# A gated DeltaNet layer on eight cores: ScalarE writes the convolution's last tap from PSUM, and the keys' decay becomes the scale of v_new

## The chip, the cores and the metric

The kernel runs on the eight NeuronCores of one Trainium2 chip. Every core holds its own 128 of the 1,024 prompt tokens, but computes the keys, values and the recurrent state over all tokens before them by itself; there is no exchange between cores. The metric is the device time in microseconds of the slowest core; the kernel before has a median of 914.64 us over three runs (914.61 to 921.76).

## The reference

One layer of a hybrid decoder, for a prompt of 1,024 tokens and for eight single tokens. After an RMSNorm one projection gives the queries, keys and values of a dilated attention and those of a gated DeltaNet. What matters here is the DeltaNet branch: a causal convolution of width four over each channel of q, k and v, then SiLU, then the recurrence by chunks.

```python
xc = jnp.concatenate([buf.astype(x.dtype), x], axis=1)
y = xc[:, 0:L] * w[0]
for j in range(1, CONV_W):
    y = y + xc[:, j:j + L] * w[j]
return jax.nn.silu(y), xc[:, -(CONV_W - 1):]
...
v_new = u_c - w_c @ S
o_c = (q_c * jnp.exp(gc_c)[..., None]) @ S + attn_c @ v_new
g_last = gc_c[..., -1]
S = (S * jnp.exp(g_last)[..., None, None]
     + jnp.einsum('bhck,bhcv->bhkv', k_c * jnp.exp(g_last[..., None] - gc_c)[..., None], v_new))
```

The last tap, `w[3]`, multiplies the row itself; the other three multiply the rows before it. In the state's update a row of `k` times its decay meets the same row of `v_new`, so the decay, one number per row, may stand at either of the two.

## The kernel before

The kernel has two programs, one behind the other: the first makes projections, convolutions and the DeltaNet recurrence and then the keys and values of the attention, up to about 583 us; the second has the attention, the gates, the output projections and the feed-forward part. The change touches the first alone.

Its order is a table of steps. A step is one k of a projection: three matmuls of 342 columns (`w_lo` by `hT_hi`, `w_hi` by `hT_lo`, `w_hi` by `hT_hi`). A head has 50 steps: 24 for k, in three cuts of 342 tokens, 24 for v in three cuts, two for q. Each engine walks through the same steps in the same order and does what is its own at each; semaphores order the engines against one another, so an instruction that waits holds up everything behind it on its engine.

The work behind a head's projection is laid at fixed distances from it, in "turns". Step `50 (h + 1) + t` is time `t` of head `h`: at `t` of 0 to 6 ScalarE takes the SiLU of k, v and q (it loads another table for it and the old one afterwards); at 6 TensorE turns k to tokens and ScalarE copies it out as `k_tok` and squares it (the sums are `k_ss`); at 10 VectorE makes the columns `col` and the products `vb`; from 14 on come the decays, the Gram matrices, a small solve of 16 x 16 blocks (between two DMA round trips through `base_scr`), and the inverses `u_inv`. From `t` = 84 on a chain of eight chunks, six steps each, carries the state: TensorE multiplies keys by `state` (L474), VectorE makes `neg_r` of it (L867), TensorE multiplies `u_inv` by that (L487), ScalarE copies `v_new` out of PSUM (L670), TensorE multiplies `k_tok` by `v_new` (L496), VectorE makes the next `state` (L880; for the first chunk a copy, L877). So in the steps of one head's projection also run the early turn of the head before it and the chain of the two heads before that.

The convolution: ScalarE copies each finished cut from PSUM to `raw` (L599; for q to `q_raw`). VectorE then makes, in pieces of 324, 348 and 352 tokens, four taps for k and v each: a TENSOR_SCALAR for the first (L771) and three SCALAR_TENSOR_TENSOR that add to it (L774), one per step; and four taps of 128 tokens for q.

The projection's weights arrive in 32 bits; ScalarE rounds them to `w_hi` (L544) and GpSimd takes the difference to `w_lo` (L675), once per split, two splits a head. GpSimd's other work in these steps is the product of `k_tok` by the keys' decay, `cold` (L978), once a head.

Of the kernel before, what the change touches and what calls it, by code (L numbers as in the profile page):

```python
# [19 lines left out]
ALU = mybir.AluOpType  # L20
# [30 lines left out]

PIECES = (0, 324, 672, L)
H = 50
RING_A, RING_C = 4, 9
# [55 lines left out]
def build(nc, a, o):  # L110
# [22 lines left out]
    with ctx:  # L133
# [22 lines left out]
        def bank(n, first=0, width=512):  # L156
# [39 lines left out]
        T = {n: sig(n, per) for n, per in dict(  # L196
            k_turned=2, k_tok=2, k_ss=1, k_ln=1, k_cols=1, k_exp=1, k_dec=1, v_turned=2, vb=2, rows=3,
            bounded=3, e_exp=3, gram=2, n_made=2, solve=29, t_ev=1, w16=1, w16_ev=1, x16=1, t16=1,
# [38 lines left out]
        neg_r = sb(pa, "neg_r", [P, P])  # L237
        v_new = sb(pa, "v_new", [P, P])
        q_s = sb(pa, "q_s", [P, P])
# [225 lines left out]
        def pe_chain(pe, h, t):  # L465

            c, n = divmod(t - C_FIRST, C_STEP)
            if t < C_FIRST or c >= NC:
                return
            kc = kT[:, h % 4, P * c:P * c + P]  # L470
            if n == 0:
                if c:
                    wait(pe, C["state"], h, c)
                    nc.tensor.matmul(bank(6, 0, P), kc, state[c % 2][:], start=True, stop=True).then_inc(C["ks"].sem, 1)  # L474
                if c == NC - 1:
                    wait(pe, silu, h, 3)
                    if h:
                        wait(pe, C["o_made"], h - 1, 1)
                    nc.tensor.matmul(bank(7, P, P), qT[:, h], state[c % 2][:], start=True, stop=True)
                    nc.tensor.matmul(bank(7, 2 * P, P), kc, qT[:, h], start=True, stop=True).then_inc(C["q_mm"].sem, 1)  # L480
            if n == 2:
                wait(pe, T["u_done"], h, 1)
                if c:
                    wait(pe, C["neg_r"], h, c)
                elif h:
                    wait(pe, C["o_made"], h - 1, 1)
                nc.tensor.matmul(bank(6, P, P), u_inv[h % 2][:, c], neg_r[:] if c else vb[h % 3][:, 0],  # L487
                                 start=True, stop=True).then_inc(C["v_mm"].sem, 1)
            if n == 4:
                wait(pe, C["v_new"], h, c + 1)  # L490
                wait(pe, T["k_dec"], h, 1)
                if c == 0 and h:
                    wait(pe, C["state"], h - 1, NC)
                if c == NC - 1:
                    wait(pe, C["att"], h, 1)
                nc.tensor.matmul(bank(7, 0, P), k_tok[h % 3][:, c], v_new[:], start=True, stop=True).then_inc(C["s_mm"].sem, 1)  # L496
                if c == NC - 1:
                    nc.tensor.matmul(bank(6, 2 * P, P), att_T[:], v_new[:], start=True, stop=True).then_inc(C["o_mm"].sem, 1)

# [70 lines left out]
        def act_proj(act, step):  # L570
# [9 lines left out]
            if cut.kind in "kv":  # L580
                tile = 2 * cut.index + (cut.kind == "v")
                if cut.part == 0 and tile:
                    act.wait_ge(taps, 12 * tile)
                if cut.part == 2:
                    nc.scalar.activation(tails[:, HB * (1 + (cut.kind == "v")) + cut.index],
                                         bank(b, L - 3 - 2 * CUT, 4), ACT.Copy)
                dst, width = raw[:, 3 + CUT * cut.part:3 + CUT * cut.part + CUT], CUT
            elif cut.kind == "q":
                if cut.index:
                    act.wait_ge(qtaps, 4 * cut.index)  # L590
                nc.scalar.activation(tails[:, cut.index], bank(b, QW - 5, 4), ACT.Copy)
                dst, width = q_raw[:], QW
            else:
# [7 lines left out]
        def act_delta(act, h, t):  # L601
            if T_SILU <= t < T_SILU + 4:
                n, half = divmod(t - T_SILU, 2)
                x = (vT[:] if n else kT[:, h % 4])[:, L // 2 * half:L // 2 * half + L // 2]
                act.wait_ge(taps, 12 * (2 * h + n + 1))
                last = nc.scalar.activation(x, x, ACT.Silu)
                if half:
                    last.then_inc(silu.sem, 1)
            if t == T_SILU + 6:
                act.wait_ge(qtaps, 4 * (h + 1))  # L610
                nc.scalar.activation(qT[:, h], qT[:, h], ACT.Silu).then_inc(silu.sem, 1)
# [45 lines left out]
        def act_chain(act, h, t):  # L657
# [8 lines left out]
            if n == 2:  # L666
                wait(act, C["v_mm"], h, c + 1)
                if c == 0 and h:
                    wait(act, C["o_mm"], h - 1, 1)
                nc.scalar.activation(v_new[:], bank(6, P, P), ACT.Copy, scale=-1.0 if c else 1.0).then_inc(C["v_new"].sem, 1)  # L670

# [82 lines left out]
        def dve_proj(v, step):  # L754
            for cut, piece, j in conv_at.get(step, ()):
                if cut.kind == "q":
                    n, sm, done, ch, src, dst = 0, qtaps, 4 * cut.index, cut.index, q_raw[:, 1 + j:1 + j + P], qT[:, cut.index]
                else:
                    n, sm = int(cut.kind == "v"), taps
                    done, ch = 12 * (2 * cut.index + n) + 4 * piece, HB * (1 + n) + cut.index  # L760
                    first, end = PIECES[piece:piece + 2]
# [3 lines left out]
                if j == 0:  # L765
                    v.wait_ge(cut_ev, cut.no + (1 if cut.kind == "q" else piece - 1))
                    if cut.kind == "k" and cut.index >= 4:
                        wait(v, C["s_mm"], cut.index - 4, NC)
                    if cut.kind == "v" and cut.index:
                        wait(v, T["v_turned"], cut.index - 1, 2)  # L770
                    nc.vector.tensor_scalar(dst, src, wj, None, ALU.mult).then_inc(sm, 1)  # L771
                else:
                    v.wait_ge(sm, done + j)
                    nc.vector.scalar_tensor_tensor(dst, src, wj, dst, ALU.mult, ALU.add).then_inc(sm, 1)  # L774

# [83 lines left out]
        def dve_chain(v, h, t):  # L859
# [13 lines left out]
            if n == 4:  # L873
# [4 lines left out]
                else:  # L878
                    wait(v, C["state"], h, c)
                    nc.vector.scalar_tensor_tensor(new, state[c % 2][:], eg_end[:, h, c:c + 1], bank(7, 0, P),  # L880
                                                   ALU.mult, ALU.add).then_inc(C["state"].sem, 1)
                if c == NC - 1:
# [91 lines left out]

        def pool_delta(pool, h, t):
            if t == T_ROWS:
                wait(pool, T["k_exp"], h, 1)
                nc.gpsimd.tensor_tensor(k_tok[h % 3][:], k_tok[h % 3][:],  # L978
                                        cold[:, h, 1].unsqueeze(2).to_broadcast([P, NC, P]), ALU.mult).then_inc(T["k_dec"].sem, 1)

        u_clear, x_lns = sem("u_clear"), sem("x_lns")
# [9 lines left out]
        for cut in cuts:  # L991
# [3 lines left out]
            if cut.kind == "q" or cut.kind in "kv" and cut.part == 2:  # L995

                starts = {"k": (last - 15, last - 6, last + 3), "v": (last - 8, last - 4, last + 1), "q": (last + 3,)}[cut.kind]
                for piece, first in enumerate(starts):
                    for j in range(4):
                        conv_at.setdefault(first + j, []).append((cut, piece, j))  # L1000
# [5 lines left out]
        with nc.Block() as block:  # L1006
# [65 lines left out]
            def _(pool):  # L1072
                pool_start(pool)
                for step in range(steps):
                    for n in split_at.get(step, ()):
                        low_weights(nc.gpsimd, pool, n)
                    for h, t in turns(step):
                        pool_delta(pool, h, t)

                for x in start_sems:  # L1080
# [851 lines left out]
```

## Time and profile before

| | |
|---|---|
| median of three runs, slowest core | 914.64 us |
| profiled execution, span of its slowest core (core 0) | 900.2 us |
| spans of the eight cores | 881.8 to 900.2 us |
| TensorE matmul busy | 776.8 us (86%) |
| VectorE busy | 383.9 us (43%) |
| ScalarE busy | 267.6 us (30%) |
| GpSimd busy | 116.6 us (13%) |

The span runs from the first to the last instruction of the core; the time of a run also holds what lies around it, and the median stands 14.4 us above the profiled span. The busy shares are means over both programs; the stretches below tell them apart. PE is TensorE, PEld its weight loads, DVE VectorE, ACT ScalarE, POOL GpSimd, SP the engine that issues DMAs; L771 is line 771 of the kernel.

### The profile page before, as it was taken

The numbers are of one execution on the slowest core, as the hardware profiler recorded it, in microseconds if no ns is written. First come the engines' busy times: TensorE is split into PE (matmuls) and PEld (weight loads), VectorE is DVE, ScalarE is ACT, GpSimd is POOL, SyncE is SP. The second block draws the span as 40 slices with busy tenths as digits, with TensorE's granted clock in tenths as the row PEclk, the third lists the DMA queues.
The fourth block names the chain that finished last, engine by engine and source line by source line (L and its number), as shares of the span: only waits on it lengthen the run. The fifth ranks groups of instructions, "written<-read, shape, count | busy, mean of one in ns | idle before, by whom it ended". The sixth has DMA issues, their size and how long they took to land. (4 is left out here: it accounts for less than half of the span.)

```text
span 900.2 us, 14490 instructions; the slowest of 8 cores (881.8 to 900.2 us)
## 1 busy us (share of the span) xinstructions
PE 776.8 (86%) x5780; PEld 732.8 (81%) x5780; DVE 383.9 (43%) x959; ACT 267.6 (30%) x671; POOL 116.6 (13%) x53
## 2 busy tenths in 40 slices
PE   0669977999899999999997999597999497999996
PEld 0258877899898989898897999597877497899996
DVE  1836558676767686767551210014433021100001
ACT  2433434262525244252521231132432302100002
POOL 1422021110101111111111221203210000000000
PEclk9979988999999999999998999799998889899999
DMA  8453311111111111112344369699953987588880
GB/s 148 86 97 120 134 46 54 35 48 31 54 30 54 31 53 29 31 28 56 103 85 76 114 117 99 172 281 310 311 185 40 56 259 233 163 297 289 290 294 25
DMA packets 64284, 111.68 MB, mean 124 GB/s; under 512 B 29237, under 2 KB 41653, under 8 KB 63413
## 3 DMA queue, kind: packets, MB, share of 16 engines
q1 hardware_dynamic: 63354, 108.80, 46.6%
q10 hardware_dynamic: 864, 1.97, 0.6%
q8 instruction: 46, 0.75, 0.4%
q14 instruction: 20, 0.16, 0.1%
HBM read 100.10 MB, written 15.35 MB: 128 GB/s over the span
## 5 line engine op out<-in xcount | busy, mean ns | idle before, releaser
L292 PE MATMUL ps<-hT_hi,w_lo 128*128 128x342 f32 (+3 forms) x576 | 207.5, 360 | 11.6 <-POOL w_lo L675 11.6
L293 PE MATMUL ps<-hT_lo,w_hi 128*128 128x342 f32 (+3 forms) x576 | 186.7, 324 | 0.0
L294 PE MATMUL ps<-hT_hi,w_hi 128*128 128x342 f32 (+3 forms) x576 | 186.1, 323 | 0.0
L292 PEld LDWEIGHTS ps<-hT_hi,w_lo 128*128 128x128 f32 x576 | 113.7, 197 | 13.9 <-issue 7.1
L675 POOL TENSOR_TENSOR w_lo<-ring_a,w_hi 128x1024 fp32r<-128x1024 f32 x27 | 64.2, 2378 | 418.8 <-ACT w_hi L544 418.8
L293 PEld LDWEIGHTS ps<-hT_lo,w_hi 128*128 128x128 f32 x576 | 113.7, 197 | 0.2 <-issue 0.2
L294 PEld LDWEIGHTS ps<-hT_hi,w_hi 128*128 128x128 f32 x576 | 112.7, 196 | 0.0
L670 ACT ACTIVATE v_new<-ps 128x128 f32<-128x128 f32 x64 | 17.4, 272 | 102.7 <-PE ps L487 102.7
L774 DVE SCALAR_TENSOR_TENSOR vT<-raw,convw,vT 128x324 f32<-128x324 f32 (+2 forms) x72 | 43.3, 602 | 1.9
L774 DVE SCALAR_TENSOR_TENSOR kT<-raw,convw,kT 128x324 f32<-128x324 f32 (+2 forms) x72 | 41.9, 582 | 1.1
L1565 PE MATMUL ps<-h,kT 128*128 128x130 f32 x320 | 38.3, 278 | 0.0
L1663 DVE TENSOR_TENSOR act_T<-ps,up 128x130 f32<-128x130 f32 x22 | 6.5, 293 | 73.7 <-PE ps L1565 73.7
L1565 PE MATMUL ps<-h,ring_c 128*128 128x130 f32 x304 | 36.1, 279 | 2.1 <-DVE h L1586 2.1
L1565 PEld LDWEIGHTS ps<-h,kT 128*128 128x128 f32 x320 | 37.5, 194 | 0.0
L1565 PEld LDWEIGHTS ps<-h,ring_c 128*128 128x128 f32 x304 | 35.3, 193 | 2.4 <-DVE h L1586 2.3
L312 PE MATMUL ps<-kT,ones 128*128 128x342 f32 x6 | 4.5, 852 | 36.8 <-POOL kT L685 27.9
L312 PEld LDWEIGHTS ps<-kT,ones 128*128 128x128 f32 x6 | 1.5, 309 | 38.0 <-issue 21.6
L474 PE MATMUL ps<-state,kT 128*128 128x128 f32 x112 | 23.2, 289 | 10.5 <-DVE state L880 9.8
L544 ACT ACTIVATE w_hi<-ring_a 128x1024 fp32r<-128x1024 f32 x28 | 29.4, 1048 | 9.9 <-DMA ring_a<-in_w 9.9
L487 PE MATMUL ps<-neg_r,u_inv 128*128 128x128 f32 x112 | 22.6, 284 | 11.1 <-DVE neg_r L867 11.1
L436 PE MATMUL ps<-t_inv,n_T 128*128 128x64 f32 x256 | 30.4, 272 | 0.1
L474 PEld LDWEIGHTS ps<-state,kT 128*128 128x128 f32 x112 | 18.8, 191 | 14.4 <-DVE state L880 14.4
(310 smaller groups left out, 1420.8 us busy)
## 6 DMA issues: line engine op xcount, KB each, us to landing
kT<-in_w SPq DMA_DIRECT2D x49, 512.0 KB, 5.2
ring_c<-in_w SPq DMA_DIRECT2D x48, 512.0 KB, 5.3
ring_a<-in_w SPq DMA_DIRECT2D x40, 512.0 KB, 4.4
vT<-in_w SPq DMA_DIRECT2D x13, 512.0 KB, 4.9
bias_scr<-bias_row SPq DMA_DIRECT2D x1, 4602.0 KB
x_buf<-in_x SPq DMA_DIRECT2D x3, 1368.0 KB, 16.9
K_scr<-stage SPq DMA_DIRECT2D x6, 171.0 KB, 3.4
out_K<-stage SPq DMA_DIRECT2D x6, 171.0 KB, 4.5
```

The costliest lines, as they stand in the source:

```text
L292: nc.tensor.matmul(out, w_l, x_h, start=start, stop=False)
L293: nc.tensor.matmul(out, w_h, x_l, start=False, stop=False)
L294: return nc.tensor.matmul(out, w_h, x_h, start=False, stop=stop)
L436: last = nc.tensor.matmul(bank(5, 64 * c, 64), n_T[:, c], t_even[:, c, :, 0], start=True, stop=True)
L474: nc.tensor.matmul(bank(6, 0, P), kc, state[c % 2][:], start=True, stop=True).then_inc(C["ks"].sem, 1)
L487: nc.tensor.matmul(bank(6, P, P), u_inv[h % 2][:, c], neg_r[:] if c else vb[h % 3][:, 0], start=True, stop=True).then_inc(C["v_mm"].sem, 1)
L544: nc.scalar.activation(w_hi[n % 2][:], ring(split_ring[n])[0], ACT.Copy).then_inc(w_hi_done, 1)
L670: nc.scalar.activation(v_new[:], bank(6, P, P), ACT.Copy, scale=-1.0 if c else 1.0).then_inc(C["v_new"].sem, 1)
L675: engine.tensor_tensor(w_lo[n % 2][:], ring(split_ring[n])[0], w_hi[n % 2][:].bitcast(FP), ALU.subtract).then_inc(w_lo_done, 1)
L774: nc.vector.scalar_tensor_tensor(dst, src, wj, dst, ALU.mult, ALU.add).then_inc(sm, 1)
L1565: last = nc.tensor.matmul(out, ring(r)[0][:, j], x, start=start and i == 0, stop=stop and i == len(rhs) - 1)
L1663: nc.vector.tensor_tensor(act_T[:, n], bank(4 + n % 3, 0, OWN), up[:, n % 4], ALU.mult).then_inc(B["act_made"], 1)
```

## The change

Two edits. First, when ScalarE copies a finished cut to `raw`, it now first writes the same cut, times the convolution's last weight, from PSUM into the destination of the convolution (`kT`, `vT` or `qT`). VectorE then adds the other three taps, all SCALAR_TENSOR_TENSOR, so each piece has three instructions instead of four. The waits for the destination to be free move with it, from VectorE to ScalarE. Second, the product of `k_tok` and the decay on GpSimd goes; ScalarE's copy of `v_new` gets the decay as its scale, from a column of `cold`, instead of a constant, and is called `v_dec`. The state's update subtracts instead of adding. In the last chunk, where `v_new` itself is needed for the output, ScalarE makes a second copy, into `neg_r`, with a constant scale.

The edits, without the tile and semaphore declarations:

```diff
@@ -50,6 +50,8 @@
 PIECES = (0, 324, 672, L)
+QTAPS = 3
+TAPS = QTAPS * (len(PIECES) - 1)
 H = 50
...
@@ -488,14 +491,13 @@
                 wait(pe, C["v_new"], h, c + 1)
-                wait(pe, T["k_dec"], h, 1)
                 if c == 0 and h:
                     wait(pe, C["state"], h - 1, NC)
                 if c == NC - 1:
                     wait(pe, C["att"], h, 1)
-                nc.tensor.matmul(bank(7, 0, P), k_tok[h % 3][:, c], v_new[:], start=True, stop=True).then_inc(C["s_mm"].sem, 1)
+                nc.tensor.matmul(bank(7, 0, P), k_tok[h % 3][:, c], v_dec[:], start=True, stop=True).then_inc(C["s_mm"].sem, 1)
                 if c == NC - 1:
-                    nc.tensor.matmul(bank(6, 2 * P, P), att_T[:], v_new[:], start=True, stop=True).then_inc(C["o_mm"].sem, 1)
+                    nc.tensor.matmul(bank(6, 2 * P, P), att_T[:], neg_r[:], start=True, stop=True).then_inc(C["o_mm"].sem, 1)
 
...
@@ -579,16 +581,26 @@
                 tile = 2 * cut.index + (cut.kind == "v")
-                if cut.part == 0 and tile:
-                    act.wait_ge(taps, 12 * tile)
+                if cut.part == 0:
+                    if tile:
+                        act.wait_ge(taps, TAPS * tile)
+                    if cut.kind == "k" and cut.index >= 4:
+                        wait(act, C["s_mm"], cut.index - 4, NC)
+                    if cut.kind == "v" and cut.index:
+                        wait(act, T["v_turned"], cut.index - 1, 2)
                 if cut.part == 2:
                     nc.scalar.activation(tails[:, HB * (1 + (cut.kind == "v")) + cut.index],
                                          bank(b, L - 3 - 2 * CUT, 4), ACT.Copy)
                 dst, width = raw[:, 3 + CUT * cut.part:3 + CUT * cut.part + CUT], CUT
+                first, end = CUT * cut.part, min(CUT * cut.part + CUT, L)
+                ch = HB * (1 + (cut.kind == "v")) + cut.index
+                nc.scalar.activation((vT[:] if cut.kind == "v" else kT[:, cut.index % 4])[:, first:end],
+                                     bank(b, 0, end - first), ACT.Copy, scale=convw[:, ch, 3:4])
             elif cut.kind == "q":
                 if cut.index:
-                    act.wait_ge(qtaps, 4 * cut.index)
+                    act.wait_ge(qtaps, QTAPS * cut.index)
                 nc.scalar.activation(tails[:, cut.index], bank(b, QW - 5, 4), ACT.Copy)
+                nc.scalar.activation(qT[:, cut.index], bank(b, 4, P), ACT.Copy, scale=convw[:, cut.index, 3:4])
                 dst, width = q_raw[:], QW
...
@@ -602,12 +614,12 @@
                 x = (vT[:] if n else kT[:, h % 4])[:, L // 2 * half:L // 2 * half + L // 2]
-                act.wait_ge(taps, 12 * (2 * h + n + 1))
+                act.wait_ge(taps, TAPS * (2 * h + n + 1))
                 last = nc.scalar.activation(x, x, ACT.Silu)
                 if half:
                     last.then_inc(silu.sem, 1)
             if t == T_SILU + 6:
-                act.wait_ge(qtaps, 4 * (h + 1))
+                act.wait_ge(qtaps, QTAPS * (h + 1))
                 nc.scalar.activation(qT[:, h], qT[:, h], ACT.Silu).then_inc(silu.sem, 1)
...
@@ -667,7 +679,12 @@
                     wait(act, C["o_mm"], h - 1, 1)
-                nc.scalar.activation(v_new[:], bank(6, P, P), ACT.Copy, scale=-1.0 if c else 1.0).then_inc(C["v_new"].sem, 1)
+                if c == 0:
+                    wait(act, T["k_exp"], h, 1)
+                last = nc.scalar.activation(v_dec[:], bank(6, P, P), ACT.Copy, scale=cold[:, h, 1, c:c + 1])
+                if c == NC - 1:
+                    last = nc.scalar.activation(neg_r[:], bank(6, P, P), ACT.Copy, scale=-1.0)
+                last.then_inc(C["v_new"].sem, 1)
 
...
@@ -754,24 +771,19 @@
                 if cut.kind == "q":
-                    n, sm, done, ch, src, dst = 0, qtaps, 4 * cut.index, cut.index, q_raw[:, 1 + j:1 + j + P], qT[:, cut.index]
+                    n, sm, done, ch, src, dst = 0, qtaps, QTAPS * cut.index, cut.index, q_raw[:, 1 + j:1 + j + P], qT[:, cut.index]
                 else:
                     n, sm = int(cut.kind == "v"), taps
-                    done, ch = 12 * (2 * cut.index + n) + 4 * piece, HB * (1 + n) + cut.index
+                    done, ch = TAPS * (2 * cut.index + n) + QTAPS * piece, HB * (1 + n) + cut.index
                     first, end = PIECES[piece:piece + 2]
                     src = raw[:, first + j:end + j]
                     dst = (vT[:] if n else kT[:, cut.index % 4])[:, first:end]
                 wj = convw[:, ch, j:j + 1]
                 if j == 0:
                     v.wait_ge(cut_ev, cut.no + (1 if cut.kind == "q" else piece - 1))
-                    if cut.kind == "k" and cut.index >= 4:
-                        wait(v, C["s_mm"], cut.index - 4, NC)
-                    if cut.kind == "v" and cut.index:
-                        wait(v, T["v_turned"], cut.index - 1, 2)
-                    nc.vector.tensor_scalar(dst, src, wj, None, ALU.mult).then_inc(sm, 1)
                 else:
                     v.wait_ge(sm, done + j)
-                    nc.vector.scalar_tensor_tensor(dst, src, wj, dst, ALU.mult, ALU.add).then_inc(sm, 1)
+                nc.vector.scalar_tensor_tensor(dst, src, wj, dst, ALU.mult, ALU.add).then_inc(sm, 1)
 
...
@@ -878,7 +890,7 @@
                     nc.vector.scalar_tensor_tensor(new, state[c % 2][:], eg_end[:, h, c:c + 1], bank(7, 0, P),
-                                                   ALU.mult, ALU.add).then_inc(C["state"].sem, 1)
+                                                   ALU.mult, ALU.subtract).then_inc(C["state"].sem, 1)
                 if c == NC - 1:
...
@@ -972,12 +984,6 @@
 
-        def pool_delta(pool, h, t):
-            if t == T_ROWS:
-                wait(pool, T["k_exp"], h, 1)
-                nc.gpsimd.tensor_tensor(k_tok[h % 3][:], k_tok[h % 3][:],
-                                        cold[:, h, 1].unsqueeze(2).to_broadcast([P, NC, P]), ALU.mult).then_inc(T["k_dec"].sem, 1)
-
         u_clear, x_lns = sem("u_clear"), sem("x_lns")
...
@@ -996,7 +1002,7 @@
                 for piece, first in enumerate(starts):
-                    for j in range(4):
+                    for j in range(QTAPS):
                         conv_at.setdefault(first + j, []).append((cut, piece, j))
```

On VectorE around the first chunk of a head's chain, the rows from the first `state` copy of a head on; before:

```order
L877 COPY state<-ps 128x128
L771 TENSOR_SCALAR vT<-raw,convw 128x324
L774 SCALAR_TENSOR_TENSOR vT<-raw,convw,vT 128x324
L867 SCALAR_TENSOR_TENSOR neg_r<-ps,cold,vb 128x128
L774 SCALAR_TENSOR_TENSOR vT<-raw,convw,vT 128x324 x2
L771 TENSOR_SCALAR vT<-raw,convw 128x348
```

and of the change (L889 is the copy, L786 the taps, L879 `neg_r`):

```order
L889 COPY state<-ps 128x128
L786 SCALAR_TENSOR_TENSOR vT<-raw,convw,vT 128x324 x2
L879 SCALAR_TENSOR_TENSOR neg_r<-ps,cold,vb 128x128
L786 SCALAR_TENSOR_TENSOR vT<-raw,convw,vT 128x324
L786 SCALAR_TENSOR_TENSOR vT<-raw,convw,vT 128x348 x2
```

Two taps stand between the copy and `neg_r` before and after; the TENSOR_SCALAR has become a SCALAR_TENSOR_TENSOR, and behind `neg_r` one tap is gone.

On ScalarE from the q cut of a head on, through the SiLUs to the squares of the keys; before:

```order
L599 ACTIVATE q_raw<-ps 128x134
L606 ACT_TABLE_LOAD
L606 ACTIVATE kT<-kT 128x512 x2
L606 ACTIVATE vT<-vT 128x512 x2
L670 ACTIVATE v_new<-ps 128x128
L611 ACTIVATE qT<-qT 128x128
L612 ACT_TABLE_LOAD
L620 ACTIVATE k_tok<-ps 128x512 x2
L599 ACTIVATE raw<-ps 128x342
L626 ACTIVATE n_T,k_ss<-k_tok 128x128 x8
```

and of the change:

```order
L603 ACTIVATE qT<-ps,convw 128x128
L611 ACTIVATE q_raw<-ps 128x134
L618 ACT_TABLE_LOAD
L618 ACTIVATE kT<-kT 128x512 x2
L618 ACTIVATE vT<-vT 128x512 x2
L684 ACTIVATE v_dec<-ps,cold 128x128
L623 ACTIVATE qT<-qT 128x128
L624 ACT_TABLE_LOAD
L632 ACTIVATE k_tok<-ps 128x512 x2
L597 ACTIVATE kT<-ps,convw 128x342
L611 ACTIVATE raw<-ps 128x342
L638 ACTIVATE n_T,k_ss<-k_tok 128x128 x8
```

Two copies are new in this run, that of q ahead of `q_raw` and that of the next head's first k cut ahead of `raw`, and `v_new` has become `v_dec` with its scale read from `cold`.

On VectorE behind the columns of a head; before:

```order
L783 SCALAR_TENSOR_TENSOR col<-k_ss,gend 128x8
L790 TENSOR_TENSOR vb<-ps,beta 128x512
L774 SCALAR_TENSOR_TENSOR kT<-raw,convw,kT 128x324
L790 TENSOR_TENSOR vb<-ps,beta 128x512
L880 SCALAR_TENSOR_TENSOR state<-state,eg_end,ps 128x128
```

and of the change:

```order
L795 SCALAR_TENSOR_TENSOR col<-k_ss,gend 128x8
L802 TENSOR_TENSOR vb<-ps,beta 128x512 x2
L892 SCALAR_TENSOR_TENSOR state<-state,eg_end,ps 128x128
L879 SCALAR_TENSOR_TENSOR neg_r<-ps,cold,vb 128x128
L811 SCALAR_TENSOR_TENSOR n_T<-ps,col,mask 128x128 x8
```

The tap between the two `vb` is gone, since the piece's third tap is its last and stands one step earlier.

## Rows read from the trace of the kernel before

**Rows 1.** Stretch 180 to 480, core 0: busy us (x instructions) of PE, PEld, DVE, ACT, POOL; PEclk; DMA share; GB/s

```profile
180.00:480.00 300.00, 283.77 (x2177) 272.65 (x2177) 205.18 (x564) 118.89 (x333) 39.61 (x19) 1.00 0.19 49
```

**Rows 2.** Waits of TensorE, 60 to 560: waiter <- waited for: us, times, longest

```profile
PE ps L487 <- DVE neg_r L867: 11.1, 11, 1.6
```

**Rows 3.** Timeline of TensorE: start, us, what [idle before <- releaser]

```profile
144.89 1.94 PE L401 MATMUL ps<-ident,vT 128*128 128x128 f32 x8 [5.37 <-ACT k_tok L620]
...
179.37 0.46 PE L487 MATMUL ps<-neg_r,u_inv 128*128 128x128 f32 x2 [1.65 <-DVE neg_r L867]
...
241.98 0.46 PE L487 MATMUL ps<-neg_r,u_inv 128*128 128x128 f32 x2 [0.26 <-DVE neg_r L867]
...
246.14 0.49 PE L474 MATMUL ps<-state,kT 128*128 128x128 f32 x2 [0.75 <-DVE state L880]
...
426.60 0.46 PE L487 MATMUL ps<-neg_r,u_inv 128*128 128x128 f32 x2 [1.64 <-DVE neg_r L867]
```

**Rows 4.** Timeline of VectorE around step 40 of the fourth head's projection

```profile
225.33 2.50 DVE L771 TENSOR_SCALAR vT<-raw,convw 128x324 f32<-128x324 f32 x1
227.87 0.56 DVE L774 SCALAR_TENSOR_TENSOR vT<-raw,convw,vT 128x324 f32<-128x324 f32 x1
228.34 0.34 DVE L867 SCALAR_TENSOR_TENSOR neg_r<-ps,cold,vb 128x128 f32<-128x128 f32 x1
```

**Rows 5.** Timeline of GpSimd at three places

```profile
87.00 2.40 POOL L675 TENSOR_TENSOR w_lo<-ring_a,w_hi 128x1024 fp32r<-128x1024 f32 x1 [14.62 <-ACT w_hi L544]
...
118.31 1.99 POOL L978 TENSOR_TENSOR k_tok<-k_tok,cold 128x1024 f32<-128x1024 f32 x1
...
225.27 2.38 POOL L675 TENSOR_TENSOR w_lo<-ring_a,w_hi 128x1024 fp32r<-128x1024 f32 x1 [25.08 <-ACT w_hi L544]
```

**Rows 6.** Timeline of VectorE at the first two of these places

```profile
86.43 3.91 DVE L774 SCALAR_TENSOR_TENSOR vT<-raw,convw,vT 128x324 f32<-128x324 f32 x3
...
119.07 1.61 DVE L774 SCALAR_TENSOR_TENSOR kT<-raw,convw,kT 128x348 f32<-128x348 f32 x1
```

**Rows 7.** Timeline of ScalarE behind the fourth head's q cut

```profile
234.19 0.17 ACT L591 ACTIVATE tails<-ps 128x4 f32<-128x4 f32 x1 [0.64 <-PE ps L363]
...
240.68 0.47 ACT L599 ACTIVATE raw<-ps 128x342 f32<-128x342 f32 x1
...
243.36 0.27 ACT L670 ACTIVATE v_new<-ps 128x128 f32<-128x128 f32 x1
243.51 0.30 ACT L631 ACTIVATE k_ss<-k_ss,eps 128x8 f32<-128x8 f32 x1
```

**Rows 8.** ScalarE by line: busy us, mean ns of one, idle before, releaser

```profile
L670 ACT ACTIVATE v_new<-ps 128x128 f32<-128x128 f32 x64 | 17.4, 272 | 102.7 <-PE ps L487 102.7
...
L665 ACT ACTIVATE q_s<-ps,eg_own 128x128 f32<-128x128 f32 x8 | 2.9, 368 | 19.4 <-PE ps L480 19.4
```

**Rows 9.** Timeline of VectorE behind the fourth head's q cut, at its columns

```profile
244.69 0.54 DVE L774 SCALAR_TENSOR_TENSOR kT<-raw,convw,kT 128x324 f32<-128x324 f32 x1
245.15 0.68 DVE L790 TENSOR_TENSOR vb<-ps,beta 128x512 f32<-128x512 f32 x1
```

**Rows 10.** Timelines of VectorE and ScalarE at the start-up wait

```profile
134.66 0.36 DVE L771 TENSOR_SCALAR vT<-raw,convw 128x324 f32<-128x324 f32 x1
...
141.17 1.15 ACT L606 ACTIVATE vT<-vT 128x512 f32<-128x512 f32 x2 [4.87 <-DVE vT L774]
```

**Rows 11.** Core 0's stretch; then TensorE's timeline and a stretch of cores 7 and 2

```profile
142.50:149.30 6.80, 4.41 (x18) 4.44 (x19) 3.69 (x9) 6.33 (x24) 0.00 (x0) 0.50 0.32 120
...
483.77 0.49 PE L474 MATMUL ps<-state,kT 128*128 128x128 f32 x2 [2.29 <-DVE state L880]
483.80:490.60 6.80, 6.80 (x49) 6.80 (x50) 1.40 (x4) 1.95 (x4) 2.17 (x1) 1.00 0.92 162
...
486.43 0.80 PE L474 MATMUL ps<-state,kT 128*128 128x128 f32 x2 [2.49 <-DVE state L880]
486.00:489.40 3.40, 2.97 (x12) 2.97 (x13) 0.73 (x3) 0.10 (x1) 0.00 (x0) 0.50 0.93 155
```

More of the change, by code:

```diff
@@ L196, in build @@
         T = {n: sig(n, per) for n, per in dict(
-            k_turned=2, k_tok=2, k_ss=1, k_ln=1, k_cols=1, k_exp=1, k_dec=1, v_turned=2, vb=2, rows=3,
+            k_turned=2, k_tok=2, k_ss=1, k_ln=1, k_cols=1, k_exp=1, v_turned=2, vb=2, rows=3,
             bounded=3, e_exp=3, gram=2, n_made=2, solve=29, t_ev=1, w16=1, w16_ev=1, x16=1, t16=1,
@@ L237, in build @@
         neg_r = sb(pa, "neg_r", [P, P])
-        v_new = sb(pa, "v_new", [P, P])
+        v_dec = sb(pa, "v_dec", [P, P])
         q_s = sb(pa, "q_s", [P, P])
@@ L1076, in _ @@
                         low_weights(nc.gpsimd, pool, n)
-                    for h, t in turns(step):
-                        pool_delta(pool, h, t)
                 for x in start_sems:
```

## The prediction

> **What bounds the kernel now.** I read the stretches first. From 180 to 480 us TensorE is busy 283.8 of 300 us at full clock, VectorE 205 and ScalarE 119 [rows 1]: TensorE sets the pace, and the other engines matter only where TensorE stops for them. All that the change touches lies in the program that ends near 583 us. So the second view is the list of TensorE's waits in that program [rows 2]; its longest line is 11.1 us, eleven times, for `neg_r` from VectorE. The timeline of TensorE then shows where they fall in one head, and every head's projection from the third to the eighth repeats it [rows 3]: 1.64 us before the matmul of L487, in step 40 of 50, six times from 179.37 to 426.60; 0.26 us before L487 at 241.98, five times; 0.75 us before L474 at 246.14, where VectorE's `state` is awaited, five times, and a shorter sixth behind the last head's q cut. The single wait of 5.37 us at 144.89 is the start-up's.
>
> **Wait 1, step 40.** The obvious culprit is the first tap of the piece `vT[0:324]`. It should take 0.4 us and takes 2.50, from 225.33 to 227.83; the second tap runs behind it, and then `neg_r` starts at 228.34 [rows 4]. The reason is GpSimd: its product `w_lo` runs from 225.27 to 227.65 [rows 5], and the tap ends 0.18 us behind it. This tap, a TENSOR_SCALAR, is just what the change takes off VectorE. But the order shows that a SCALAR_TENSOR_TENSOR over the same 324 columns now stands in its place, between the `state` copy and `neg_r`, where there were two operations before and are two afterwards. So the question is whether that form is held up by GpSimd too. It is: the one of L774 that starts at 119.07, during the GpSimd product of 118.31 to 120.30, takes 1.61 us, and three that run across the `w_lo` of 87.00 take 3.91 [rows 5, 6], where one takes 0.54 alone [rows 9]. It ends 0.38 us behind GpSimd's end, 0.2 later than the TENSOR_SCALAR did. The new scale of `v_new` from a column moves `w_hi` on ScalarE, and with it `w_lo`, by up to 0.10 us (0.368 less 0.272 [rows 8]). If VectorE then comes first, the second tap is held instead of the first, with the same end. So wait 1 does not go; it grows by 0.17 to 0.30 us. I take 0.25: six times, **+1.5 us**.
>
> The Trainium skill, SBUF — State Buffer, "Who interferes with whom", says the same: a VectorE instruction with two SBUF inputs contends with a GpSimd instruction that reads SBUF, and the second to issue is blocked in full. [...]
>
> **Waits 2 and 3, ScalarE's run after the q cut.** From the q cut (234.19) ScalarE works without a pause until `k_ss` at 243.51, then VectorE makes `col`, two `vb` products with a tap between, and `state`, and TensorE waits for `state` [rows 3, 7, 9]. This run is the real path there, and the change puts work into it: the scaled copy of the q cut, and that of the next head's first k cut, ahead of the `raw` copy. Operations here overlap by some 0.12 us: the `v_new` of 243.36 takes 0.27, and the next starts 0.15 behind it; `raw` takes 0.47, so it moves the next by 0.35 [rows 7]. A copy with its scale in a column takes 0.368 where one with a constant takes 0.272 [rows 8]. So the q copy costs 0.15 to 0.25 us, the k copy 0.35 to 0.45, and the two copies of `v_dec` in this run 0 to 0.10 each: together 0.50 to 0.90. The low ends hold if the column's price is hidden by the overlap. I take the high ones, as these spacings follow the durations. Given back is the fourth tap between the two `vb`: 245.15 less 244.69, 0.46 us [rows 9]. Net +0.04 to +0.44 a head; I take 0.40. The 0.26 us before L487 grow too, since the k tap on VectorE now waits for a later copy, but TensorE would have waited at L474 anyway, so they are not added. Five heads make +2.0; in the eighth, without a next k cut and without the tap, +0.15 to +0.45 for the q copy and `v_dec`, taken as 0.45. **+2.45 us.**
>
> The Trainium skill, ScalarE: Activation LUTs, "What ACT_TABLE_LOAD costs", puts a column operand at about 93 ns more per activation, near the 96 ns of the rows; if the spacing pays it too, the higher ends hold.
>
> **The start-up wait.** At 144.89 TensorE has waited 5.37 us for `k_tok`, because ScalarE could not begin `Silu(vT)` before 141.17, when VectorE was through with the v taps that it had begun at 134.66 [rows 3, 10]. Here VectorE is the path, and here the change does help. The GpSimd product of the keys' decay is gone, so the tap of 119.07 is 1.0 us shorter; the tap ahead of it, under `w_lo`, ends 0.2 later. That brings the products behind them, the DMA round trip and the solve forward by some 0.85. Between 134.66 and 141.17 three TENSOR_SCALARs of about 0.42 go (1.26), and the q tap gives 0.3. Together 2.4 us. The lower bound is 1.3 (the DMA comes back no sooner), the upper 2.6. **-2.4 us**; the wait shrinks to about 3.0 us. If the granted clock then no longer falls to one half, as it did from 142.50 to 149.30 with 4.41 us of work in it [rows 11], up to half of that, 2.2 us, comes back too; I don't count on it.
>
> **What is free.** VectorE's other lost taps: it waits for TensorE there. GpSimd's product of the keys: TensorE first needs it some 70 steps later, and no wait for it is among TensorE's. The remaining scaled copies (k and v cuts) fall where ScalarE pauses for TensorE; without that cover each would cost 0.45. The second copy of the last chunk, 0.15 us, has two steps before L496 needs it. ScalarE's new waits at the first cut of k and v (the keys four heads back, the turned v of the last head) are for matmuls 25 and 21 steps older; `raw`, `u_inv` and `v_dec` queue behind them. SP's queue is unchanged.
>
> **Sum.** +1.5 + 2.45 - 2.4 = **+1.5 us**, on the profiled core's span of 900.2. The median of the three runs, 914.64, lies 14.4 above that span, and I put the difference on the median: **916.0**. From the ends: 6 x 0.17 + 5 x 0.04 + 0.15 - 2.6 - 2.2 = -3.4, so 911; 6 x 0.30 + 5 x 0.44 + 0.45 - 1.3 = +3.2, so 918. The later part waits for DMAs that land somewhat differently in every build, say 2 us either way: 909 to 920.
>
> **Rivals.**
> 1. *The new first tap is not held by GpSimd.* Then VectorE starts `neg_r` near 226.4, when its input is there, and the six waits of 1.64 go, 9.8 us; with +2.45 and -2.4 about **905**, a little less if L487's pitch recovers too. [...] Against it: both L774 that met a GpSimd product were held. Chance 0.09, nearly all of it beyond 1%.
> 2. *The clock falls in every head* (the other side). Wait 1 is 1.64 us now, at full clock. On core 7 a wait of 2.29 us passes without a fall; on core 2 one of 2.49 is followed by 3.4 us at half clock [rows 11]. If wait 1 reached about 2.5 (0.6 more than I expect), TensorE would lose 1.7 us more per head: 6 x (0.85 + 1.7) + 0.05 = 15, so **930**. It decides at some 0.85 us of growth; my upper bound is 0.30. Chance 0.05.
> 3. *ScalarE costs more than its spacings*: the column operand or the order of two reads of one bank delays the run by another 0.8 us a head. Then five times 0.8 more, **920 to 922**, still within 1%. Chance 0.08.
> 4. *VectorE's relief is worth more*: the start-up wait vanishes with its half clock, and ScalarE pays the low ends: **909 to 911**. Chance 0.08.
>
> My forecast has 0.70. Measured against each other, these kernels can be told apart at about 1%, 9 us: below 905.5 is faster, above 923.8 slower. Faster 0.08 (most of rival 1), slower 0.06, within 1% 0.86. The range of 909 to 921 leaves out rivals 1 and 2 and little else.
>
> **What would show it.** In the changed profile: (a) the first tap of `vT[0:324]` in each head at 2.7 us and a TensorE wait of 1.8 to 1.95 us before the `neg_r` matmul; if that tap takes 0.55 and the wait is gone, rival 1 holds. (b) The period of a head up from 49.45 us (179.37 to 426.60 is five heads [rows 3]) to about 50.1. (c) ScalarE's run from the q cut to `k_ss` longer by 0.5 to 0.9 us, and the `state` wait, measured from the q cut, ending 0.4 later. (d) The start-up wait near 3 us. (e) The granted clock 1.00 from 180 to 480; any fall there is rival 2. I am wrong if the head's period falls below 49.2 or rises above 50.6.

## The result, and the profile after

The changed kernel takes **926.28 us** (median of six runs, 917.42 to 931.46) where the kernel before takes 914.92 (median of six, 914.03 to 927.25): ratio **1.0153**, 95% interval 1.0095 to 1.0210, so it is slower by some 1 to 2%. The forecast was 916.0, its range ended at 921.0. The ratio counts undisturbed runs alone, so it is not the quotient of the two medians, and in the profiled run, of 917.42 us, cores 0 to 3 had a lower clock in the second program (0.83 to 0.86 from 590 to 890 us, cores 4 to 7 0.91 to 0.95), so only the first program is read here, on core 0 as before.

The page of the changed kernel, which is of core 1, its slowest; groups of instructions (busy us, mean ns of one, idle before, releaser):

```profile
L692 POOL TENSOR_TENSOR w_lo<-ring_a,w_hi 128x1024 fp32r<-128x1024 f32 x27 | 64.4, 2384 | 442.7 <-ACT w_hi L546 442.7
L684 ACT ACTIVATE v_dec<-ps,cold 128x128 f32<-128x128 f32 x64 | 23.4, 365 | 95.4 <-PE ps L490 95.4
L490 PE MATMUL ps<-neg_r,u_inv 128*128 128x128 f32 x112 | 22.7, 284 | 15.7 <-DVE neg_r L879 15.7
```

The copy with its scale in a column takes 365 ns where that with a constant took 272 [rows 8], and TensorE's waits for `neg_r` sum to 15.7 us, on core 0 too, where core 0 before had 11.1 [rows 2].

The timeline of step 40 in the fourth head's projection, VectorE, GpSimd and TensorE, answers rows 3 to 5:

```profile
227.17 3.35 DVE L786 SCALAR_TENSOR_TENSOR vT<-raw,convw,vT 128x324 f32<-128x324 f32 x2
230.44 0.35 DVE L879 SCALAR_TENSOR_TENSOR neg_r<-ps,cold,vb 128x128 f32<-128x128 f32 x1
...
227.20 2.37 POOL L692 TENSOR_TENSOR w_lo<-ring_a,w_hi 128x1024 fp32r<-128x1024 f32 x1 [26.53 <-ACT w_hi L546]
...
230.93 0.46 PE L490 MATMUL ps<-neg_r,u_inv 128*128 128x128 f32 x2 [1.90 <-DVE neg_r L879]
```

Two taps take 3.35 us together, held until GpSimd is done, and TensorE waits 1.90 us instead of 1.64. So far it is as forecast. The next two views are not. The same wait in other heads, and the start-up wait:

```profile
144.52 1.29 PE L404 MATMUL ps<-ident,vT 128*128 128x128 f32 x8 [3.55 <-ACT k_tok L632]
...
179.26 0.68 PE L490 MATMUL ps<-neg_r,u_inv 128*128 128x128 f32 x2 [1.91 <-DVE neg_r L879]
...
281.05 0.46 PE L490 MATMUL ps<-neg_r,u_inv 128*128 128x128 f32 x2 [1.90 <-DVE neg_r L879]
332.71 0.54 PE L490 MATMUL ps<-neg_r,u_inv 128*128 128x128 f32 x2 [1.90 <-DVE neg_r L879]
```

and stretches of core 0 (us; busy us and instructions of PE, PEld, DVE, ACT, POOL; granted clock, DMA share, GB/s):

```profile
179.30:182.70 3.40, 3.40 (x13) 3.40 (x14) 1.93 (x5) 0.37 (x1) 0.00 (x0) 0.51 0.54 159
180.00:480.00 300.00, 280.08 (x2110) 268.94 (x2109) 189.61 (x512) 135.42 (x369) 28.41 (x12) 0.98 0.17 46
281.80:285.20 3.40, 3.40 (x16) 3.40 (x14) 1.48 (x4) 0.11 (x1) 0.00 (x0) 0.51 0.54 160
...
230.90:234.30 3.40, 3.37 (x24) 3.40 (x25) 2.61 (x6) 0.45 (x3) 0.00 (x0) 1.00 0.55 154
```

**The clock falls in the heads.** Before, the stretch from 180 to 480 was at 1.00 throughout [rows 1]. Now the waits that end at 179.26 and 281.05 are each followed by 3.4 us at half clock (1.2 GHz instead of 2.4), in which TensorE gets through 13 to 16 matmuls; the one that ends at 230.93, just as long, is not (24 matmuls). The price can be read from the starts: 230.93 less 179.26 is 51.67 us, a head with a fall; 281.05 less 230.93 is 50.12, one without; the next, 332.71 less 281.05, is 51.66. A fall costs **1.55 us**, over all cores 1.56. On the eight cores 30 of the 48 waits in step 40 (third to eighth head) end in one; before, none of 48. All 48 are between 1.90 and 1.91 us long.

ScalarE's run behind the q cut, answering rows 7:

```profile
236.28 0.17 ACT L602 ACTIVATE tails<-ps 128x4 f32<-128x4 f32 x1 [0.55 <-PE ps L366]
236.35 0.36 ACT L603 ACTIVATE qT<-ps,convw 128x128 f32<-128x128 f32 x1
236.60 0.28 ACT L611 ACTIVATE q_raw<-ps 128x134 f32<-128x134 f32 x1
...
243.12 0.55 ACT L597 ACTIVATE kT<-ps,convw 128x342 f32<-128x342 f32 x1
243.55 0.47 ACT L611 ACTIVATE raw<-ps 128x342 f32<-128x342 f32 x1
...
246.22 0.36 ACT L684 ACTIVATE v_dec<-ps,cold 128x128 f32<-128x128 f32 x1
246.47 0.30 ACT L643 ACTIVATE k_ss<-k_ss,eps 128x8 f32<-128x8 f32 x1
```

From the q cut to `k_ss` it is 10.19 us; before it was 243.51 less 234.19, 9.32. The 0.87 more are the q copy (0.25 to the next start), the k copy (0.43) and 0.10 for each of two `v_dec` (0.25 to the next start, 0.15 before).

TensorE's two waits around that run, and ScalarE's at the start-up:

```profile
245.01 0.46 PE L490 MATMUL ps<-neg_r,u_inv 128*128 128x128 f32 x2 [0.85 <-DVE neg_r L879]
248.64 0.49 PE L477 MATMUL ps<-state,kT 128*128 128x128 f32 x2 [0.20 <-DVE state L892]
...
141.12 1.15 ACT L618 ACTIVATE vT<-vT 128x512 f32<-128x512 f32 x2 [3.19 <-DVE vT L786]
```

### The profile page after: what moved, and what is told of

It is laid out like the page before. It is cut to its first block and busy times, and to the rows that moved or that the text cites. A ratio compares the mean times of both kernels' runs of the same rounds, so it can differ in the third digit from the quotient of the medians.

```text
span 915.6 us, 14409 instructions; the slowest of 8 cores (891.4 to 915.6 us)
## 1 busy us (share of the span) xinstructions
PE 809.5 (88%) x5780; PEld 761.3 (83%) x5780; DVE 371.8 (41%) x903; ACT 296.8 (32%) x735; POOL 100.3 (11%) x45
## 5 line engine op out<-in xcount | busy, mean ns | idle before, releaser
L295 PE MATMUL ps<-hT_hi,w_lo 128*128 128x342 f32 (+3 forms) x576 | 210.1, 365 | 7.7 <-POOL w_lo L692 7.6
L296 PE MATMUL ps<-hT_lo,w_hi 128*128 128x342 f32 (+3 forms) x576 | 189.1, 328 | 0.0
L297 PE MATMUL ps<-hT_hi,w_hi 128*128 128x342 f32 (+3 forms) x576 | 188.2, 327 | 0.0
L296 PEld LDWEIGHTS ps<-hT_lo,w_hi 128*128 128x128 f32 x576 | 115.6, 201 | 0.2 <-issue 0.2
L297 PEld LDWEIGHTS ps<-hT_hi,w_hi 128*128 128x128 f32 x576 | 114.7, 199 | 0.0
L786 DVE SCALAR_TENSOR_TENSOR vT<-raw,convw,vT 128x324 f32<-128x324 f32 (+2 forms) x72 | 55.7, 783 | 11.7 <-ACT raw L611 10.4
L684 ACT ACTIVATE v_dec<-ps,cold 128x128 f32<-128x128 f32 x64 | 23.4, 365 | 95.4 <-PE ps L490 95.4
L786 DVE SCALAR_TENSOR_TENSOR kT<-raw,convw,kT 128x324 f32<-128x324 f32 (+2 forms) x72 | 41.7, 581 | 30.5 <-ACT raw L611 29.7
L490 PE MATMUL ps<-neg_r,u_inv 128*128 128x128 f32 x112 | 22.7, 284 | 15.7 <-DVE neg_r L879 15.7
L490 PEld LDWEIGHTS ps<-neg_r,u_inv 128*128 128x128 f32 x112 | 18.7, 191 | 18.4 <-issue 18.4
L1186 PEld LDWEIGHTS ps<-h_own,ring_c 128*128 128x128 f32 x176 | 27.2, 245 | 4.2 <-issue 3.3
```

What stands on the lines that cost most here:

```text
L295: nc.tensor.matmul(out, w_l, x_h, start=start, stop=False)
L296: nc.tensor.matmul(out, w_h, x_l, start=False, stop=False)
L297: return nc.tensor.matmul(out, w_h, x_h, start=False, stop=stop)
L684: last = nc.scalar.activation(v_dec[:], bank(6, P, P), ACT.Copy, scale=cold[:, h, 1, c:c + 1])
L1186: last = nc.tensor.matmul(own_out(r), ring(r)[0][:, k], h_own[:, k, 4:], start=k == 0, stop=k == KT - 1)
```

## The experiments

The theory: the wait in step 40 has grown past a length from which TensorE's clock can fall behind it, and the falls, with 0.66 us more a head, are the loss (theory 1). The first rival: the heads are a side show and the loss arises behind them; the second: the falls come with the added work of the edits, not with this wait. The runs were on other chips, with the kernel before beside them (893.92 us for the first four, 905.38 for the next four, 895.70 for the last two), so ratios are compared. "Five heads" is the time from the q cut of the third head to that of the eighth, median of the eight cores; a fall counts if half clock begins between the start of the wait and 1.5 us behind its end.

| kernel | wait in step 40, us | falls behind it, of 48 | five heads, us | ratio to before, 95% interval |
|---|---|---|---|---|
| before | 1.64 | 0 | 247.3 | 1 |
| changed | 1.90 | 30 | 255.3 | 1.0153 (1.0095 to 1.0210) |
| changed, again | 1.90 | 35 | 256.8 | 1.0119 (0.9985 to 1.0253) |
| decay edit alone | 1.73 | 0 | 248.6 | 1.0043 (1.0001 to 1.0084) |
| convolution edit alone | 1.81 | 39 | 255.6 | 1.0139 (1.0086 to 1.0192) |
| before, one scratch operation | 1.78 | 3 | 247.9 | 1.0059 (0.9981 to 1.0138) |
| before, two | 1.81 | 43 | 255.9 | 1.0132 (1.0055 to 1.0209) |
| before, four | 2.01 | 43 | 256.9 | 1.0123 (1.0046 to 1.0200) |
| changed, `neg_r` one tap earlier | 1.31 | 0 | 247.8 | 0.9964 (0.9935 to 0.9992) |
| changed, split earlier | gone | 0 | 239.9 | 0.9932 (0.9901 to 0.9964) |
| before, split earlier | gone | 0 | 237.9 | 0.9882 (0.9835 to 0.9930) |
| decay edit alone, split earlier | gone | 0 | 238.8 | 0.9893 (0.9828 to 0.9958) |

**Each edit alone.** The decay edit alone is the kernel before with `v_dec` and without GpSimd's product; the convolution edit alone is the changed kernel with the product and `v_new` back (one line of several):

```diff
-  nc.scalar.activation(v_dec[:], bank(6, P, P), ACT.Copy, scale=cold[:, h, 1, c:c + 1])
+  nc.scalar.activation(v_new[:], bank(6, P, P), ACT.Copy, scale=-1.0 if c else 1.0)
```

> The decay edit alone on the kernel before: v_dec with its scale from a column, no GpSimd product of the keys, the convolution as before. Theory 1 (the loss is made in the heads: wait 1 before the neg_r matmul grows past a length at which the clock falls): wait 1 is 1.64 us plus 0.10 (w_hi starts 0.10 later on ScalarE), so 1.70 to 1.75; ScalarE's run from the q cut to k_ss grows by 0.20; a head's period is 49.45 + 0.1 + 0.2 = 49.75 without a fall of the clock, 51.3 with one; the time is 914.9 + 6 x 0.3 - 1 = 915 to 917 without falls. Theory 2 (the heads cost only their 4 us, the rest of the loss arises in the second program, whatever the heads do): the period as above, but the time 920 or more.

> The convolution edit alone: ScalarE writes the last tap, VectorE adds three; the decay stays a GpSimd product and v_new keeps a constant scale. Theory 1: wait 1 is 1.64 + 0.2 = 1.80 to 1.85 us, because a two-input tap held by GpSimd ends 0.2 later than a TENSOR_SCALAR; ScalarE's run grows by 0.65, less 0.46 on VectorE; the period is 49.45 + 0.2 + 0.2 = 49.85, with falls of the clock in some heads if 1.8 us is long enough for it, then 51.4; the time 915 to 917 without falls, 920 to 925 with them. Theory 2: 920 or more even where no head shows a fall.

TensorE's timeline, core 0, with the decay edit alone:

```profile
230.44 0.46 PE L487 MATMUL ps<-neg_r,u_inv 128*128 128x128 f32 x2 [1.74 <-DVE neg_r L871]
```

and with the convolution edit alone:

```profile
222.06 0.46 PE L490 MATMUL ps<-neg_r,u_inv 128*128 128x128 f32 x2 [1.81 <-DVE neg_r L875]
237.64 0.46 PE L490 MATMUL ps<-neg_r,u_inv 128*128 128x128 f32 x2 [0.85 <-DVE neg_r L875]
```

The decay edit costs 0.1 us of wait and no fall (granted clock 1.00 from 180 to 480): 49.73 us a head. With the convolution edit the wait reaches 1.81 and the clock falls in 39 of 48 heads (granted clock 0.97 from 180 to 480): 49.84 us a head without a fall, 51.41 with one. Most of the loss is that edit's. It does not yet tell whether the wait or the edit's other work makes the clock fall.

**The wait taken away.** GpSimd's `w_lo` of v's weights is what holds the tap in step 40. From the third head on both operations of that split, `w_hi` and `w_lo`, now stand at step 29 instead of 38, so that `w_lo` no longer runs beside that tap; done to the changed kernel and to the kernel before:

```diff
-        split_at.setdefault(first_step[n - 1] + ((11, 14)[(n - 1) % 2] if n <= 2 * HB else 1), []).append(n)
+        split_at.setdefault(first_step[n - 1] + ((11, 14 if n < 6 else 5)[(n - 1) % 2] if n <= 2 * HB else 1), []).append(n)
```

> The changed kernel, with w_hi and w_lo of the split made during v nine steps earlier (step 29 of a head in place of 38, from the third head on), so that the GpSimd product runs beside VectorE work that reads PSUM and not beside the first v tap. Theory 1: the first tap takes 0.55 us, wait 1 goes, no fall of the clock between 180 and 440 us, a head's period is 50.11 less 1.75 to 1.9 = 48.2 to 48.4, and the time 914.9 - 6.5 - 1 = 906 to 909. Theory 2: the heads get shorter in the same way but the time stays above 915, because the second program is slow by itself in this kernel. If the tap is slow for another reason than GpSimd, wait 1 stays at 1.9.

> The kernel before with the same move of w_hi and w_lo to step 29 and nothing else. If GpSimd's product is what holds the first tap, the TENSOR_SCALAR takes 0.4 us, wait 1 goes and a head's period is 49.45 - 1.64 to 1.8 = 47.7 to 47.8; the time 914.9 - 10 = 904 to 906. The difference of this kernel's period and after_wlo's is then what ScalarE's longer run costs alone: theory 1 expects 0.4 to 0.6 us a head. Theory 2 has no say on this kernel.

VectorE and TensorE on core 0 of the changed kernel with the split earlier:

```profile
220.34 1.14 DVE L786 SCALAR_TENSOR_TENSOR vT<-raw,convw,vT 128x324 f32<-128x324 f32 x2
221.40 0.35 DVE L879 SCALAR_TENSOR_TENSOR neg_r<-ps,cold,vb 128x128 f32<-128x128 f32 x1
...
236.06 0.46 PE L490 MATMUL ps<-neg_r,u_inv 128*128 128x128 f32 x2 [0.85 <-DVE neg_r L879]
```

The two taps take 1.14 us where they took 3.35: GpSimd had held them. The Trainium skill, SBUF — State Buffer, "Who interferes with whom", says that a VectorE instruction with two SBUF inputs contends with a GpSimd instruction that reads SBUF; the trace agrees, with 3.35 us against 1.14. The wait in step 40 is gone, no fall is left (granted clock 1.00 from 180 to 480, in both), and a head takes 47.98 us; the kernel before with the same move takes 47.58. The 0.40 between them is ScalarE's longer run, as forecast. Both kernels are faster than the kernel before, so the loss does not arise behind the heads: the first rival falls. (Their ratios, 0.9932 and 0.9882, differ by more than their heads do, but within their intervals.)

**The wait made longer without either edit.** In the kernel before, VectorE does scratch work ahead of the second chunk's `neg_r`: one operation of 48 columns, two of 16, four of 24.

```diff
+  if c == 1:
+      for i in range(2):
+          nc.vector.scalar_tensor_tensor(pad[:, i], ident[:, :16], 1.0, ident[:, :16], ALU.mult, ALU.mult)
   wait(v, C["ks"], h, c)
```

> The kernel before, with neither edit; one SCALAR_TENSOR_TENSOR of 48 columns into a scratch tile stands on VectorE ahead of the first neg_r of each head's chain. Both theories: it moves that neg_r by about 0.17 us (0.12 us of pitch plus 48 columns), so the wait of TensorE in step 40 is 1.81 us, as long as in the kernel with the convolution edit alone, while the wait before the state matmul and the rest of ScalarE's run stay as before (0.26 us at the second neg_r). Theory 1 (the length of this one wait decides whether TensorE's clock falls to one half): falls of 3.4 us in at least two of three heads from the third to the eighth, right at the end of the wait, 1.57 us each, head period 49.6 without and about 51.2 with a fall; time +1.0 + 4 to 6 times 1.57, that is 7 to 10 us, ratio 1.008 to 1.011. Theory 2 (a fall needs something else of the edits too: ScalarE's longer run, the second wait of 0.85 us, other operations on VectorE): no falls, every head 49.6, +1 us, ratio 1.001.

> As the run with one scratch operation, but with two of 16 columns: neg_r later by about 0.27 us, wait in step 40 at 1.90 us, as long as with both edits. Theory 1: falls in about two of three heads, 49.7 us without and 51.3 with one; +1.6 and 4 times 1.57, 8 us, ratio 1.009. Theory 2: no falls, 49.7 in each head, +1.6 us, ratio 1.002.

> As before, with four scratch operations of 24 columns: neg_r later by about 0.58 us, wait in step 40 at 2.2 us. Theory 1: falls in all or nearly all of the heads from the third to the eighth, 50.0 us without and about 51.6 with one; +3.5 and 6 times 1.6, 13 us, ratio 1.012 to 1.015. Theory 2: no falls, 50.0 us a head, +3.5 us, ratio 1.004.

One scratch operation, core 0, the timeline of VectorE and TensorE, and the stretch behind the wait:

```profile
216.75 0.20 DVE L868 SCALAR_TENSOR_TENSOR pad<-ident 128x48 f32<-128x48 f32 x1
216.87 0.35 DVE L871 SCALAR_TENSOR_TENSOR neg_r<-ps,cold,vb 128x128 f32<-128x128 f32 x1
...
217.37 0.46 PE L488 MATMUL ps<-neg_r,u_inv 128*128 128x128 f32 x2 [1.78 <-DVE neg_r L871]
```

```profile
217.80:221.20 3.40, 3.40 (x27) 3.40 (x26) 2.96 (x7) 0.80 (x3) 0.00 (x0) 1.00 0.55 155
```

and the same of two:

```profile
221.76 0.25 DVE L868 SCALAR_TENSOR_TENSOR pad<-ident 128x16 f32<-128x16 f32 x2
221.93 0.34 DVE L871 SCALAR_TENSOR_TENSOR neg_r<-ps,cold,vb 128x128 f32<-128x128 f32 x1
...
222.42 0.46 PE L488 MATMUL ps<-neg_r,u_inv 128*128 128x128 f32 x2 [1.81 <-DVE neg_r L871]
237.14 0.46 PE L488 MATMUL ps<-neg_r,u_inv 128*128 128x128 f32 x2 [0.26 <-DVE neg_r L871]
```

```profile
223.80:227.20 3.40, 3.40 (x16) 3.40 (x15) 2.19 (x5) 0.00 (x0) 0.00 (x0) 0.50 0.50 156
```

The scratch operations moved `neg_r` by less than I had reckoned, 0.14, 0.17 and 0.37 us, so the first run's expectation of theory 1 missed: at 1.78 us there are 3 falls, not 32, and its ratio cannot be told from 1. The second run, 0.03 us further, has 43 falls in 48, a head of 51.18 us, and is 1.3% slower, with neither edit in it and its second wait still at 0.26. A longer wait in step 40 by itself does what the change did. With four operations, 2.01 us, it is the same, 43 falls.

**The changed kernel with the wait cut short.** Both edits stay, and so do the held tap and ScalarE's run; VectorE only makes that `neg_r` ahead of the second tap:

```diff
+  for h, t in turns(step):
+      if t == C_FIRST + C_STEP:
+          dve_chain(v, h, t)
   dve_proj(v, step)
   for h, t in turns(step):
       dve_delta(v, h, t)
-      dve_chain(v, h, t)
+      if t != C_FIRST + C_STEP:
+          dve_chain(v, h, t)
```

> The changed kernel as it is, beside the others on one chip. Theory 1 (heads: +0.65 us each without a fall, and 1.57 us for each fall, in three to five of six heads; start-up wait shorter by 1.8): ratio 1.005 to 1.010 from the first program alone, and up to 1.018 with what the second program adds by chance of its transfers. Theory 2 (the loss arises behind the first program): heads as in the profile of the changed kernel, but the second program longer by over 5 us in the median of the cores.

> The changed kernel, both edits kept; on VectorE the neg_r of the second chunk stands ahead of the second tap of vT[0:324] instead of behind it. GpSimd's product, the held first tap, ScalarE's longer run and the second wait of 0.85 us stay. Theory 1 (the length of the wait in step 40 decides about the clock): that wait shrinks by one tap's pitch of 0.46 us to about 1.45 us, no fall behind it on any core, head period 49.65 us (50.11 less 0.46); against the changed kernel -0.46 x 6 - 5 x 1.57 = -10.6 us, so a ratio to the kernel before of about 1.000 (0.996 to 1.004). Theory 2 (the falls come with the added work of the edits, whatever that wait is): falls in three to five heads as in the changed kernel, period 49.65 and 51.2, ratio 1.009.

The timeline of VectorE and TensorE with the early `neg_r`, core 0, and the stretch of 180 to 480:

```profile
220.26 2.77 DVE L786 SCALAR_TENSOR_TENSOR vT<-raw,convw,vT 128x324 f32<-128x324 f32 x1
222.95 0.34 DVE L879 SCALAR_TENSOR_TENSOR neg_r<-ps,cold,vb 128x128 f32<-128x128 f32 x1
...
223.44 0.46 PE L490 MATMUL ps<-neg_r,u_inv 128*128 128x128 f32 x2 [1.31 <-DVE neg_r L879]
237.56 0.46 PE L490 MATMUL ps<-neg_r,u_inv 128*128 128x128 f32 x2 [0.86 <-DVE neg_r L879]
```

```profile
180.00:480.00 300.00, 282.46 (x2162) 270.76 (x2160) 189.20 (x519) 137.53 (x370) 30.84 (x13) 1.00 0.18 48
```

The changed kernel as it is repeats its falls beside the others (35); its ratio, 1.0119, is near the first, 1.0153, though its interval reaches just below 1. With the wait at 1.31 us there is no fall, a head takes 49.57 us (50.12 before this edit, in a head without a fall), and the kernel with both edits is 0.4% faster than the kernel before (its interval ends at 0.9992). The second rival falls too: all of the edits' work is still there, and the wait of 0.86 is too. Of the 9 us a core gains in five heads (256.8 to 247.8), five times 0.55 is the shorter wait; the rest is the falls.

**A better kernel.** The decay edit with the earlier split:

> The decay edit alone, with the split of v's weights (w_hi, w_lo) at step 29 instead of step 38 from the third head on. Theory 1: the wait in step 40 is gone, no falls, head period 47.6 to 47.8 us (as the kernel before with the moved split, 47.6, plus up to 0.1 for v_dec's two longer copies in ScalarE's run), ratio 0.986 to 0.991. Theory 2: the decay edit has a price of its own outside the heads (its ratio alone was 1.004): 0.992 or more at the same period.

47.77 us a head, and a ratio of 0.9893, where 0.992 or more would have meant a price of the decay edit outside the heads. None shows, though the interval, which ends at 0.9958, leaves room for a small one. The kernel before with the split at step 29, at 0.9882 and 47.58 us a head, is the best of those run, and 1.2% faster than the kernel before; from the decay edit's it can be told by its heads, not by its time.

## Why the prediction was wrong, point by point

- **Wait 1** was right: two held taps of 3.35 us together, a wait of 1.90 to 1.91 on every core; +0.26 us where +0.25 was taken. The edits one by one gave 0.09 (the scale of `v_dec`) and 0.17 (the tap). The tap that took the old one's place is held, so rival 1 is out.
- **ScalarE's run** was right in its upper half: +0.87 us to `k_ss`. TensorE's matmul of `state` starts 12.36 us behind the q cut where it started 11.95 behind it, +0.41 where 0.40 was taken. The wait moved: TensorE now waits 0.85 us at the second `neg_r`, and 0.20 for `state`. The Trainium skill, ScalarE: Activation LUTs, "What ACT_TABLE_LOAD costs", gives 93 ns for a column operand; here it is 365 less 272, 93, and the pitch pays it.
- **The head's period** without a fall is 50.12 us; 50.1 was said.
- **The start-up wait** came down to 3.55 to 3.60 us on all cores, on core 0 by 1.8 us where 2.4 was taken and 1.3 to 2.6 allowed. VectorE's v taps still end late there: ScalarE stands 3.19 us waiting for them, where it stood 4.87 [rows 10]. Mis-sized by 0.6. The half clock behind it, of which the prediction's sum counted nothing, is shorter too on core 0, 3.4 us where it was 6.8. The 1.8 holds with that in it: from the second head's q cut to the third's it is 51.32 us where it was 51.25, and 0.26 of wait 1 and 1.56 of a fall are in it, so 1.75 came back.
- **The step that failed is rival 2's point of decision**: "It decides at some 0.85 us of growth; my upper bound is 0.30", and with it the chance of 0.05. It decides between 0.14 and 0.17 us of growth, so the 0.25 that I forecast myself lay beyond it. The price was about right: 1.7 us was reckoned for a fall, 1.56 measured; only not every head pays it.

The sum, with what was measured: six times 0.66 us, 4.0; 30 falls on eight cores, 3.75 each, by 1.56, 5.9; less 1.8 at the start-up: +8.1 us, or +10 on a core with five falls. Measured were +11.4 between the medians, and +14.0 by the ratio, 8.7 to 19.2 by its interval. What is left over, 1 to 6 us, has no cause shown: from the eighth head's q cut to the end the cores of the kernel before take 450 to 468 us, those of the changed kernel, when profiled again, 447 to 464, and a few microseconds cannot be told from that spread.

The point of decision was put at 2.5 us from two single waits [rows 11], one of 2.29 us that passed and one of 2.49 that did not. Two such rows do not bound it. The trace of before had more: on its eight cores 15 waits of TensorE between 1.82 and 2.23 us begin at full clock, none of them in step 40, and by the count above 8 of them come with a fall. Of the 51 between 1.60 and 1.81 us, 48 of them in step 40, none does. The shortest of the eight, on core 3, TensorE's timeline and the stretch behind it:

```profile
622.45 0.80 PE L1183 MATMUL ps<-h_own,ring_c 128*128 128x130 f32 x3 [1.86 <-DMA ring_c<-in_w]
```

```profile
622.50:625.90 3.40, 3.40 (x16) 3.27 (x16) 0.17 (x1) 0.00 (x0) 3.12 (x1) 0.53 0.95 331
```

Read so, the clock falls at about every second wait of 1.9 us, the six heads lose some 3 times 1.6 us more, and the forecast would have been near 921, an estimate, with much of its weight above. These waits stand in other places than step 40, so they make the fall likely there and do not show it; the runs above do.

## What to carry to other kernels

Where TensorE stops once in each turn of a long loop at full clock, list every wait of its length in the whole trace, on all cores, with the clock behind it, before a tenth of a microsecond is added to it: the same 0.17 us, in the run with two scratch operations, cost one us in sum as a wait and by its count of falls some eight more through the clock (43 in 48, 1.56 us each). Such a step works in both directions, so an edit that looks lost can be mended by taking some tenths of a microsecond out of the one wait, here 0.59 by one exchange of two instructions or by moving the GpSimd product that holds VectorE away from it. And a bound taken from the nearest two rows is an interval with two points in it, not a limit.

## What the runs showed of the hardware

- The clock's answer to the wait is steep: of 195 waits in step 40 of 1.29 to 1.78 us 3 were followed by a fall, of 237 of 1.80 to 2.02 us 190 were. Between waits of one length the length does not decide: 30 and 35 of 48 at 1.90, 43 of 45 at 1.81, 43 of 48 at 2.01, while 2.29 once passed [rows 11]. What does was not tried and stays open.
- A short SCALAR_TENSOR_TENSOR costs VectorE more than its columns: one of 48 columns delays the next by 0.12 us (216.75 to 216.87), two of 16, with 32 columns between them, by 0.17 (221.76 to 221.93).
